# Index keys of a hybrid attention layer: rotated by channel in a PSUM bank, in place of rotated by token and transposed back

## What was changed

The transpose back to channels goes, and with it the rotation by token. The keys stay as unit 0 leaves them, by channel. Six transfers on SyncE's queue copy them: the 64 rows twice into `ik_rows`, and the rotated half-groups of 8 rows, swapped, four times into `swapped`. In the new job `ik_turn` ScalarE copies `ik_rows` to the idle bank `qb[0]`, VectorE multiplies it by the cosines, GpSimd multiplies `swapped` by the sines, and VectorE adds the two. In `ik_split` ScalarE makes the high part and VectorE the remainder from that bank. `ik_turn` stands one quarter behind `gate_rows`, `ik_split` two quarters later. The declarations of tiles and semaphores are left out of the diff below where only names change.

```diff
@@ -126,7 +126,8 @@
     first = {g: first_quarter(g) for g in GROUPS}
     put(first["iq0"], "small_tok")
-    put(first["iq0"] + 3, "ik_chan")
+    put(first["iq0"] + 9, "ik_turn")
+    put(first["iq0"] + 11, "ik_split")
     put(first["iq0"] + 8, "gate_rows")
     put(first["iq1"] + 3, "gate_cols")
     for n, u in enumerate(STAGED):
@@ -184,10 +185,10 @@
 SHARE = 640
-RING_OF = {"small_tok": "tr", "ik_chan": "tr", "gate_rows": "tr", "gate_cols": "tr", "stage_chan": "tr",
+RING_OF = {"small_tok": "tr", "gate_rows": "tr", "gate_cols": "tr", "stage_chan": "tr",
            "probs_chan": "tr", "sums_chan": "tr", "out_b_chan": "tr",
            "score": "q", "qk_b": "q", "qk_a": "q", "pv_b": "o", "pv_a": "o", "kt_b": "tr", "state_b": "o"}
-NOT_PE = ("scales_in", "scales", "decay_b", "swap", "turn", "parts", "rec", "spread", "o_scale", "gate_hi", "gate_lo")
+NOT_PE = ("scales_in", "scales", "decay_b", "swap", "turn", "parts", "rec", "spread", "o_scale", "gate_hi", "gate_lo", "ik_turn", "ik_split")
 def fills():
@@ -343,7 +344,7 @@
         x_tok = at("x_tok", [P, TILES, D_MODEL], F32, z_c)
         small_chan = at("small_chan", [SMALL, SEQ], F32, z_c)
-        ik_twice = at("ik_twice", [P, TILES, P], F32, z_c + 4096)
+        ik_rows = at("ik_rows", [P, SEQ], F32, z_c + 4096)
         f_row = at("f_row", [B_HEADS, SEQ], F32, z_c + 6144)
         max_row = at("max_row", [B_HEADS, SEQ], F32, z_c + 8192)
         two_rows = at("two_rows", [ROWS, SEQ], F32, z_h + 10240)
...
@@ -596,9 +601,7 @@
             kind = job[0]
             if kind == "small_tok":
-                eng.wait_ge(ik_ready, 1)
-            elif kind == "ik_chan":
-                eng.wait_ge(ik_lo_made, 1)
+                eng.wait_ge(small_read, 1)
             elif kind == "gate_rows":
                 eng.wait_ge(rows_read, 2)
                 eng.wait_ge(rope_made, 4)
@@ -766,6 +769,15 @@
                     for late in range(LATE0, N_SLOTS):
                         load(late)
                 load(n)
+                if n == group_slot("iq1") + 2:
+
+                    sp.wait_ge(unit_out, 1)
+                    sp.wait_ge(blank_made, 1)
+                    for e in range(2):
+                        sp.dma_start(ik_rows[e * IDX_DIM:(e + 1) * IDX_DIM, :], small_chan[0:IDX_DIM, :]).then_inc(ik_rows_in, 16)
+                        for half in range(2):
+                            to, src = e * IDX_DIM + HALF * half, HALF * (1 - half)
+                            sp.dma_start(swapped[to:to + HALF, 0, :], small_chan[src:src + HALF, :]).then_inc(ik_rows_in, 16)
                 if n == RAW - 1:
                     sp.dma_start(rope[:, :, :, :], rope_d.rearrange("(t p) a d -> p t a d", p=P)).then_inc(late_in, 16)
@@ -858,6 +870,10 @@
                                        ALU.subtract).then_inc(q_lo_made, 1)
                     pool.wait_ge(q_lo_made, h + 1)
                 for job in SIDE.get(p, []):
+                    if job[0] == "ik_turn":
+                        pool.wait_ge(rope_made, 4)
+                        pool.wait_ge(ik_rows_in, 16 * 6)
+                        pool.tensor_tensor(swapped[:, 0, :], swapped[:, 0, :], sin_t[:, :], ALU.mult).then_inc(ik_by_sin, 1)
                     if job[0] == "turn":
                         m = job[1]
                         g, b = TURNS[m]
@@ -995,9 +1011,14 @@
             def job_side(job):
                 kind = job[0]
-                if kind == "ik_chan":
-                    wait_full(act, job)
-                    act.activation(ik_hi[:, :], bank_of(job)[:, :], ACT.Copy).then_inc(ik_hi_made, 1)
+                if kind == "ik_turn":
+
+                    act.wait_ge(ik_rows_in, 16 * 6)
+                    act.wait_ge(h_lo_made, KT)
+                    act.activation(qb[0][:, :], ik_rows[:, :], ACT.Copy).then_inc(ik_in_bank, 1)
+                elif kind == "ik_split":
+                    act.wait_ge(ik_turned, 1)
+                    act.activation(ik_hi[:, :], qb[0][:, :], ACT.Copy).then_inc(ik_hi_made, 1)
                 elif kind == "small_tok":
                     act.wait_ge(gate_in, 1)
@@ -1019,6 +1040,8 @@
                     n, k = divmod(job[1], 4)
                     act.wait_ge(unit_out, UNIT[(TURNED[n], KW - 1)] + 1)
+                    if n == 0:
+                        act.wait_ge(ik_turned, 1)
                     if n:
                         act.wait_ge(turned, KW * n)
                     e, half = divmod(k, 2)
@@ -1309,7 +1332,7 @@
             def small(job):
                 wait_full(dve, job)
                 v = bank_of(job)[:, 0:TILES * SMALL].rearrange("p (t n) -> p t n", n=SMALL)
-                gates, keys = v[:, :, SMALL_A:SMALL], v[:, :, 0:IDX_DIM]
+                gates = v[:, :, SMALL_A:SMALL]
                 link(dve.tensor_tensor(gates, gates, gate_bias[:, :].unsqueeze(1).to_broadcast([P, TILES, 2 * B_HEADS]),
                                        ALU.add))
@@ -1317,16 +1340,9 @@
                 dve.scalar_tensor_tensor(out=gate_t[:, :, :], in0=gates[:, :, B_HEADS:], scalar=-1.0,
                                          in1=gate_x[:, :, B_HEADS:], op0=ALU.mult, op1=ALU.max).then_inc(gate_in, 1)
-                dve.tensor_copy(ik_twice[:, :, 0:IDX_DIM], keys)
-                dve.tensor_copy(ik_twice[:, :, IDX_DIM:P], keys)
-                link(dve.tensor_scalar(idx_w[:, :, :], v[:, :, IDX_DIM:SMALL_A], float(IDX_HEADS) ** -0.5, None, ALU.mult))
-                parts = keys.rearrange("p t (a d) -> p t a d", d=HALF)
-                dve.tensor_tensor(parts[:, :, 2:4, :], parts[:, :, 1::-1, :],
-                                  rope[:, :, 1, :].rearrange("p t (a d) -> p t a d", d=HALF), ALU.mult)
-                link(dve.tensor_tensor(small_t[:, :, :], keys[:, :, 0:ROT], rope[:, :, 0, :], ALU.mult))
-                dve.tensor_tensor(ik_twice[:, :, 0:ROT], keys[:, :, ROT:2 * ROT], small_t[:, :, :], ALU.add)
-                dve.tensor_tensor(ik_twice[:, :, IDX_DIM:IDX_DIM + ROT], keys[:, :, ROT:2 * ROT], small_t[:, :, :], ALU.add)\
-                    .then_inc(ik_ready, 1)
+                dve.tensor_scalar(idx_w[:, :, :], v[:, :, IDX_DIM:SMALL_A], float(IDX_HEADS) ** -0.5, None, ALU.mult)\
+                    .then_inc(small_read, 1)
+                dve.wait_ge(small_read, 1)
                 dve.wait_ge(blank_made, 1)
                 dve.tensor_copy(gate_l[:, :, 64:P].rearrange("p t (a d) -> p t a d", d=32)[:, :, :, 0:ROT], rope[:, :, :, :])
@@ -1405,9 +1421,16 @@
                     wait_full(dve, job)
                     src = bank_of(job)[:, 0:TILES * ROWS].rearrange("p (t a h) -> p a t h", a=2, h=32)
                     dve.tensor_copy(gate_tok[:, :, :, :], src[:, :, :, 0:B_HEADS]).then_inc(gate_tok_made, 1)
-                elif kind == "ik_chan":
+                elif kind == "ik_turn":
+                    dve.wait_ge(rope_made, 4)
+                    dve.wait_ge(ik_in_bank, 1)
+                    dve.tensor_tensor(qb[0][:, :], qb[0][:, :], cos_t[:, :], ALU.mult).then_inc(ik_by_cos, 1)
+                    dve.wait_ge(ik_by_cos, 1)
+                    dve.wait_ge(ik_by_sin, 1)
+                    dve.tensor_tensor(qb[0][:, :], qb[0][:, :], swapped[:, 0, :], ALU.add).then_inc(ik_turned, 1)
+                elif kind == "ik_split":
                     dve.wait_ge(ik_hi_made, 1)
-                    dve.tensor_tensor(ik_lo[:, :], bank_of(job)[:, :], ik_hi[:, :].bitcast(F32), ALU.subtract)\
+                    dve.tensor_tensor(ik_lo[:, :], qb[0][:, :], ik_hi[:, :].bitcast(F32), ALU.subtract)\
                         .then_inc(ik_lo_made, 1)
                 elif kind == "parts":
                     b = job[1]
@@ -1692,10 +1715,6 @@
                     for j in range(TILES):
                         ins = pe.transpose(bank[:, j * SMALL:(j + 1) * SMALL], small_chan[:, j * P:(j + 1) * P],
                                            ident[0:SMALL, 0:SMALL])
-                elif kind == "ik_chan":
-                    pe.wait_ge(ik_ready, 1)
-                    for j in range(TILES):
-                        ins = pe.transpose(bank[:, j * P:(j + 1) * P], ik_twice[:, j, :], ident[:, :])
                 elif kind == "gate_rows":
                     pe.wait_ge(gate_logs, 1)
                     for j in range(TILES):
@@ -1715,7 +1734,7 @@
                     i, h = SCORES[s]
                     w = (i + 1) * P
                     if s == 0:
-                        wait_read(pe, ("ik_chan",))
+                        pe.wait_ge(ik_lo_made, 1)
                     if s in (0, 8, 24, 40):
                         wait_read(pe, ("stage_chan", STAGED.index(("iq0" if h < 8 else "iq1", i))))
```

## What the kernel has to compute

```python
def partial_rope(x, pos):
    d = x.shape[-1]; rd = d // 4; half = rd // 2
    inv = ROPE_THETA ** (-(jnp.arange(half) * 2.0 / rd))
    ang = pos[:, None] * inv[None, :]
    cos, sin = jnp.cos(ang)[:, None, :], jnp.sin(ang)[:, None, :]
    x1, x2, rest = x[..., :half], x[..., half:rd], x[..., rd:]
    return jnp.concatenate([x1 * cos - x2 * sin, x1 * sin + x2 * cos, rest], axis=-1)

h = rmsnorm(x, norm_g[l])
... i_q, i_k, i_w ... = jnp.split(h @ w_in[l], offsets, axis=-1)
q_i = partial_rope(i_q.reshape(Bsz, S, IDX_HEADS, IDX_DIM), pos)
k_i = partial_rope(i_k[:, :, None, :], pos)[:, :, 0]
...
s_idx = jnp.einsum('bthd,bsd->bths', qi_b, ki32) * (IDX_DIM ** -0.5)
score = jnp.einsum('bth,bths->bts', wi_b, jax.nn.relu(s_idx))
score = jnp.where(admissible[None], score, -jnp.inf)
_, idx = lax.top_k(score, k_sel)
```

## Where the time went without the edit

| what | value |
|---|---|
| time, median of 3 runs | 498.1 us (497.74 to 498.28) |
| the profiled execution, its own time | 497.84 us |
| its span in the profile | 495.8 us |
| mean granted TensorE clock | 0.997 of full speed |
| TensorE matmul busy | 486.3 us, 98% |
| VectorE busy | 254.6 us, 51% |
| ScalarE busy | 242.9 us, 49% |
| GpSimd busy | 237.9 us, 48% |
| chain that ended last, share of TensorE | 97% |
| one projection matmul, 128x512 | mean 390 to 405 ns |

### One profiled run, no edit

One profiled execution on the slowest core, in us unless ns is written; L12 is line 12 of the kernel. 1 busy time (PEld: TensorE's weight loads), 2 busy tenths in 40 slices (PEclk: granted clock), 3 DMA queues, 4 the chain that ended last, 5 costly groups with the idle time before them and its releaser, 6 DMA issues.

```text
span 495.8 us, 6585 instructions
## 1 busy us (share of the span) xinstructions
PE 486.3 (98%) x2370; PEld 401.5 (81%) x2370; DVE 254.6 (51%) x557; ACT 242.9 (49%) x443; POOL 237.9 (48%) x152
## 2 busy tenths in 40 slices
PE   7999999999999999999999999999999999999995
PEld 6788888888888888888877877888888888887885
DVE  3775778866999986517754555320111011135433
ACT  6876754544534885545666853512331233241422
POOL 4767131375557773256387452426643564362000
PEclk9999999999999999999999999999999999999998
DMA  8654422422242253122122134134314435352111
GB/s 285 201 150 130 134 86 78 107 86 80 68 129 86 85 149 85 44 65 71 44 78 68 52 97 106 51 98 129 80 50 125 127 88 181 115 177 121 42 61 67
DMA packets 45672, 50.52 MB, mean 102 GB/s; under 512 B 5220, under 2 KB 30468, under 8 KB 45576
## 3 DMA queue, kind: packets, MB, share of 16 engines
q1 hardware_dynamic: 43944, 47.65, 32.7%
q10 hardware_dynamic: 1696, 2.45, 1.7%
HBM read 47.44 MB, written 2.12 MB: 100 GB/s over the span
## 4 chain that ended last, share of the span: by engine, by line
PE 97%; DMA 1%; DVE 1%; ACT 0%; issue 0%; SPq 0%; DVEq 0%; ACTq 0%
PE pj L1658 24%; PE pj L1660 24%; PE pj L1659 24%; PE ob L1788 2%; PE tr L1780 2%; PE qb L1725 2%; PE qb L1724 2%; PE ob L1660 1%; PE qb L1660 1%; PE ob L1658 1%; PE qb L1658 1%; PE ob L1659 1%; PE qb L1659 1%; DMA x_tok<-in_x 1%; PE qb L1773 1%; PE qb L1772 1%
## 5 line engine op out<-in xcount | busy, mean ns | idle before, releaser
L583 POOL TENSOR_TENSOR w_lo<-w_raw,w_hi 128x1024 fp32r<-128x1024 f32 (+1 forms) x70 | 167.9, 2411 | 117.9 <-ACT w_hi L986 117.7
L1658 PE MATMUL pj<-h_hi,w_hi 128*128 128x512 f32 x288 | 113.0, 392 | 0.0
L1659 PE MATMUL pj<-h_lo,w_hi 128*128 128x512 f32 x288 | 112.4, 390 | 0.0
L1660 PE MATMUL pj<-h_hi,w_lo 128*128 128x512 f32 x288 | 112.3, 390 | 0.0
L986 ACT ACTIVATE w_hi<-w_raw 128x1024 fp32r<-128x1024 f32 x71 | 72.9, 1050 | 7.4 <-DMA w_raw<-in_w_out 6.2
L1658 PE MATMUL pj<-w_hi,h_hi 128*128 128x512 f32 x168 | 68.0, 405 | 0.0
L1660 PE MATMUL pj<-w_hi,h_lo 128*128 128x512 f32 x168 | 65.8, 392 | 0.0
L1659 PE MATMUL pj<-w_lo,h_hi 128*128 128x512 f32 x168 | 65.7, 391 | 0.0
L1660 PEld LDWEIGHTS pj<-h_hi,w_lo 128*128 128x128 f32 x288 | 54.1, 188 | 11.6
L1658 PEld LDWEIGHTS pj<-h_hi,w_hi 128*128 128x128 f32 x288 | 54.1, 188 | 10.5 <-issue 0.2
L1659 PEld LDWEIGHTS pj<-h_lo,w_hi 128*128 128x128 f32 x288 | 54.1, 188 | 9.9
(11 more groups left out here) (255 smaller groups left out, 862.7 us busy)
## 6 DMA issues: line engine op xcount, KB each, us to landing
w_raw<-in_w_in SPq DMA_DIRECT2D x59, 512.0 KB, 3.6
w_raw<-in_w_out SPq DMA_DIRECT2D x5, 512.0 KB, 3.7
x_tok<-in_x SPq DMA_DIRECT2D x4, 512.0 KB, 5.1
w_raw<-in_w_branch_a SPq DMA_DIRECT2D x8, 256.0 KB, 2.8
w_raw<-in_w_branch_b SPq DMA_DIRECT2D x8, 256.0 KB, 3.1
x_again<-in_x SPq DMA_DIRECT2D x1, 2048.0 KB, 9.4
w_late<-in_w_out SPq DMA_DIRECT2D x3, 512.0 KB, 6.9
out<-y_norm SPq DMA_DIRECT2D x4, 320.0 KB, 2.4
```

Of the source, the lines that this page charges most:

```text
L583: eng.tensor_tensor(lo[:, 0:m], raw_slot(n)[:, 0:m], hi[:, 0:m].bitcast(F32), ALU.subtract).then_inc(lo_by_dve if n in DVE_SLOTS else lo_b ...
L1658: pe.matmul(bank, a_hi, b_hi, start=first, stop=False)
L1659: pe.matmul(bank, a_hi, b_lo, start=False, stop=False)
L1660: return pe.matmul(bank, a_lo, b_hi, start=False, stop=last)
```

## Measured

The edit cost 0.79% of the run time.

| | before | after |
|---|---|---|
| median | 498.05 us (6 runs) | 501.97 us (6 runs, 500.67 to 503.11) |
| ratio after / before | | 1.0079, 95% interval 1.0069 to 1.0089 |
| span of the profiled execution | 495.8 us | 500.1 us |
| TensorE's wait for the third unit's rotation | none | 3.07 us |
| start of that unit's transposes | 41.26 us | 43.89 us |

What follows compares the result with a forecast made beforehand. TensorE was taken to bound the kernel where the change acts. Minus 0.44 us for the removed transposes plus 0.5 us of waiting came to about zero, so the forecast was 498.0 us, between 497.3 and 498.8 us.

Steps and rivals of the forecast that it cites:

- TensorE bounds this stretch: Between 14 and 48 us TensorE is busy 98% of the span, so only its work or waits move the end.
- The transposes that go: One group of four 128x128 transposes of the doubled keys leaves TensorE, worth about 0.44 us.
- The transfers, the ScalarE copy and the removed VectorE operations: Six transfers near 21 us, over ten microseconds early, and one ScalarE copy are added; seven small VectorE operations leave without gain.
- Three VectorE operations, 2.0 us: Between gate rows and third unit's rotation; rotation ends near 41.2 to 41.4 us, TensorE asks at 40.8, waits about 0.5.
- The GpSimd product costs nothing: One added GpSimd multiply, about 1.3 us, runs while VectorE still scans gate rows; no cost was counted for it.
- The way in which it would be slower: At the rotation VectorE waits for sine product and key's high part; TensorE stands 1.5 us; 499.2 us. Slower by over 0.2%: 0.07.
- Only the wait itself was reckoned as its price: TensorE's wait at the third unit's transposes counted as about 0.5 us; slack after that is wide, so nothing more adds up.

## Afterwards

### Why the prediction was wrong

The kernel took 501.97 us; 498.0 us with a range of 497.3 to 498.8 was forecast. The main cause of the slowdown is the new GpSimd multiplication by the sines. It runs beside two VectorE operations of the gate rows that work on SBUF alone, and these stood: they took 1.34 and 2.78 us instead of 0.41 and 0.68. With that multiplication alone added to the kernel before, and no other part of the change, both took the same 1.34 and 2.78 us and the kernel took 499.55 us. With the changed kernel's multiplication merely held back until the gate rows were done, both took 0.41 and 0.68 us and it took 498.69 us. The product cost less in the kernel before because the third unit's rotation had slack there: it ended at 39.39 us and TensorE took it up at 41.26. In the changed kernel three added VectorE operations had used that slack up, so nearly all of what VectorE lost reached TensorE.

- **TensorE bounds this stretch, and only its own work or waits count.** Right. TensorE was 4.1 us late at the first score matmul, at 49 us, and 4.0 us late at the last matmul of the kernel.
- **The transposes that go are worth 0.44 us.** Right, slightly low. With the rotation's arithmetic left out TensorE stood 0.53 us ahead, and the kernel took 497.32 us, 0.1 to 1.9 thousandths under before by the interval.
- **The transfers, the ScalarE copy and the removed VectorE operations (six by the diff, not seven) are free.** Right within 0.1 us: all three are part of that same run, and TensorE was 0.53 us ahead in it. The margin was smaller than reckoned: the transfers were issued from 22.1 to 26.1 us, not near 21, and ScalarE read them at 34.6.
- **Three VectorE operations, 2.0 us, enter the chain ahead of the third rotation, and TensorE waits about 0.5 us.** The mechanism is there and small. With only the sine product left out these operations all ran, and TensorE reached the transposes at 40.96 us instead of 40.73: 0.23 us. Two terms were off. The gate rows, reckoned 0.3 us earlier than before, ended 0.6 us earlier where nothing stood (36.50 us against 37.10, with the product held back). And the sum itself, 39.39 + 2.0 - 0.3, gives 41.1 us and not 41.2 to 41.4; the rotation ended at 40.81.
- **The GpSimd product costs nothing, about 1.3 us "while VectorE still scans gate rows".** This is the step that failed. It was reckoned as work of an engine with room to spare. But the product ended at 36.43 us, VectorE's first operation ended 0.3 us after that, and the next one then came behind the start of GpSimd's weight remainder (36.40 us) and stood until that ended as well, at 38.98 us. The gate rows ended at 39.5 us, where 36.8 had been reckoned, and the rotation at 43.74 instead of 41.2 to 41.4. In the kernel before, the last gate-row operation began at 36.42 us and the remainder at 36.43, and the operation took its 0.68 us.
- **The way in which it would be slower: TensorE stands 1.5 us, 499.2 us, because VectorE waits for the sine product and the key's high part.** Neither wait was there. The product was ready 3.7 us before VectorE added it; what made VectorE late was the product's running, not its lateness.
- **Only the wait itself was reckoned as its price.** That missed over a third of the loss. After the wait of 3.07 us TensorE's granted clock fell to 0.50, its level of 1.2 GHz, from about 45 to 48 us. From the transposes to the first score matmul it took 5.30 us (43.89 to 49.19), where the kernel before took 3.82 us (41.26 to 45.08): 1.48 us more for the same work. With a wait of 0.98 us (the product held back) and of 1.15 us (the product added to the kernel before) the clock stayed at 1.00 and that stretch took 3.83 us. That the long wait brought the fall is read from this order in one trace; no run tested it by itself.

The ledger, by where TensorE's transposes of the third unit begin: 41.26 us before; 40.73 with no rotation arithmetic; 40.96 with VectorE's part of it; 43.89 as changed; 41.80 with the same product held back behind the gate rows. So VectorE's operations are 0.23 us. The product is 2.93 us where the change puts it, nearly the 3.03 us by which the two gate-row operations grew. Behind the gate rows it is 0.84 us, since VectorE then waits for it; the other 2.09 us are the price of its place. Against before that is -0.53 + 0.23 + 2.93 = 2.63 us, and the lower clock adds 1.48 us: 4.11 us, against a measured difference of the medians of 3.92 us.

The Trainium skill, "SBUF — State Buffer", section "SBUF: two separate sides", describes such a thing: VectorE and GpSimd share a pair of SBUF ports under an exclusive lock, held for a whole instruction by whichever starts first. A VectorE operation wants it when it runs in a two-port mode, or when it has two SBUF inputs and the GpSimd operation reads SBUF. The trace agrees: the last gate-row operation has two SBUF inputs and ran 2.78 us instead of 0.68, while operations on 128x512 with one operand in PSUM kept their 0.70 us beside GpSimd. The operation that took 1.34 us has one SBUF input, so by that rule it would have run in a two-port mode, which no run here shows. No run here looked at the ports themselves; that the product's running makes these operations stand is shown, how the hardware does it is the page's account.

What stays open is why the changed kernel spreads. Its six runs lie between 500.67 and 503.11 us, six of before within 0.62 us. The mean granted clock of each run points at the lower clock: 0.998 and 0.997 in the two shortest runs (500.67 and 500.96 us), 0.992 in the longest. The runs of the kernel before at its usual time show 0.997 to 1.000. The shortest run of the changed kernel is 2.6 us above before, as much as the 2.63 us by which the transposes came later and nothing for the clock. When the clock fell and returned is known only for the profiled execution (501.93 us).

### What to carry to other kernels

Before work is put on an engine with room, look at what its neighbour does in that stretch: a VectorE operation on SBUF alone that starts behind a GpSimd operation may stand until that one ends, and an operation pushed back once may fall behind the next GpSimd operation as well, so 1.3 us of work cost VectorE 3 us here. A narrow order in the trace before is worth a look: the last gate-row operation began at 36.42 us and the GpSimd remainder at 36.43. That the reverse order alone would have cost time there is likely from the rest, but no run shows it. And a single wait of TensorE isn't priced by its length alone: check the granted clock behind it.

### What the runs showed of the hardware

- An operation that stands is recorded as busy, not as waiting: the 0.68 us operation shows 2.78 us with no idle time ahead, and in the chain that ended last its 2.78 us appear as VectorE's work. Its duration against the same line of the other kernel gives it away.
- The kernel before already had such a case. Its VectorE operation on `gate_l` and `gate_t` (128x16, both in SBUF) took 1.25 us, from 28.68 us, while GpSimd made weight remainders one behind the other, and ended at 29.93 us, just behind the start of the next remainder at 29.85. An operation of that size with one SBUF input took 0.18 us in the same kernel. In the changed kernel it began 0.96 us earlier, took 2.03 us and ended at 29.75 us, again just behind the start of the next remainder (29.68 us). TensorE did not wait behind them in either kernel.

```profile
28.68 1.25 DVE L1339 TENSOR_TENSOR gate_l<-gate_l,gate_t 128x16 f32<-128x16 f32 x1
29.85 2.42 POOL L583 TENSOR_TENSOR w_lo<-w_raw,w_hi 128x1024 fp32r<-128x1024 f32 x1
```

- It seems to work in both directions. The sine product took 1.69 us when it began 0.6 us ahead of the end of a VectorE scan on SBUF (it began at 34.74 us, the scan ended at 35.34), and 1.29 us when VectorE did nothing of that kind.
- Few partitions are enough: the gate-row operations that stood touched 4 partitions only, beside a GpSimd operation on 128.
- TensorE's clock at 0.50 began about 1 us after TensorE had resumed, not in the wait, which is recorded at 1.00, and lasted some 3 us while it was busy all the time. The Trainium skill, "TensorE: Matmul & The Clock Gate", section "What's actually happening", gives the clock two levels, 1.2 and 2.4 GHz; the trace agrees, with whole microseconds at 0.50 and at 1.00 and mixed ones at 0.91 and 0.88.
